# The last two down chunks of a feed-forward layer, token block by token block

## What was changed

Behind each feed-forward layer, TensorE takes the last two down chunks for block 0 and then for block 1, where it took one chunk and then the other. Each `add` on VectorE is followed at once by the scaling of the same block for the next norm. Where a value projection comes first (stick attention and the shared keys and values), the first column chunk's half for block 0 goes ahead of the transposes of block 1, and no warming matmuls run ahead of it. Two of the four key chunks of the second memory layer move from the seam of the first feed-forward layer to the seam between the first memory layer and that feed-forward layer. On VectorE, an attention's `contexts` go ahead of its `shares` or `keeps`. The loops over hidden chunks make fewer turns, and the rest is unrolled. ScalarE's program changes in `meanwhile` alone.

```diff
@@ -348,10 +349,11 @@
                ("meanwhile", mem_k(0) + mem_v(0), mem_k_to + v_to)]
         for l in range(2):
             if l == 1:
-                net += [("meanwhile", mem_k(1), mem_k_to), ("att", "band", qkv_cols, "w_o_att"),
+                net += [("meanwhile", mem_k(1)[2:], mem_k_to[2:]), ("att", "band", qkv_cols, "w_o_att"),
                         ("meanwhile", mem_v(1), v_to)]
-            net += [("cols", mem_q(l), q_to), ("softmax", 4), ("rows", "w_mem_o", l),
-                    ("post",), ("norm", "at"), ("relu_ff", l)]
+            net += [("cols", mem_q(l), q_to), ("softmax", 4), ("rows", "w_mem_o", l)]
+            net += [("meanwhile", mem_k(1)[:2], mem_k_to[:2])] if l == 0 else [("post",), ("norm", "at")]
+            net += [("relu_ff", l)]
         net += [("post",), ("norm", "at")]
         for l in range(2):
             net += [("swiglu", "ffn1", l), ("add", 0.5)]
@@ -698,13 +700,16 @@
             def meanwhile(specs, to, at, behind_rows):
                 then = behind_post(at)
                 post(at, behind_rows)
-                for i in range(len(specs)):
+                n = len(specs)
+                for i in range(n):
                     hi(at.chunk + i + AHEAD)
-                    if i == len(specs) - 1:
+                    if n > 2 and i == n - 1:
                         norm_hi("at", then, Y)
                     copied(i, specs, to, at)
                     if i == 0:
                         norm_guess("at", then)
+                if n == 2:
+                    norm_hi("at", then, Y)
 
             def cols(specs, to, at):
                 for i in range(len(specs)):
...
@@ -1016,8 +1021,9 @@
                         V.tensor_tensor(l[part], tiles(banks[:, 2 * b + k, :], 4), h[part].bitcast(f32),
                                         ALU.subtract).then_inc(at_lo, 1)
 
-            def norm(to, at):
-                norm_scale(to, at)
+            def norm(to, at, behind_add):
+                if not behind_add:
+                    norm_scale(to, at)
                 if to == "out":
                     return
                 if at.chunk == 0:
...
@@ -1048,7 +1054,7 @@
                     if i == n - 1:
                         norm_lo("at", then, Y)
 
-            def add(factor, at):
+            def add(factor, at, then):
                 for b in range(TB):
                     if b == 0:
                         dve.wait_ge(y_ready, at.y)
@@ -1056,6 +1062,7 @@
                         dve.wait_ge(chunk_done, at.chunk)
                     V.scalar_tensor_tensor(x[:, b, :], Y[:, 2 * b:2 * b + 2, :].rearrange(flat), factor, x[:, b, :],
                                            ALU.mult, ALU.add).then_inc(x_ready, 1)
+                    scaled(x[:, b, :], b, then).then_inc(xn_ready, 1)
 
             def cols(first, n, at):
                 for i in range(first, n):
...
@@ -1233,13 +1240,13 @@
                             fold(p)
                     if kind == "band" and j - 1 in TURNS_BEHIND:
                         probs_out(TURNS_BEHIND[j - 1], at)
+                    for k in CONTEXTS_BEHIND.get(j - 1, ()):
+                        contexts(k, at, kind)
                     if p is not None:
                         if kind == "band":
                             shares("band", p, at)
                         else:
                             keeps(p)
-                    for k in CONTEXTS_BEHIND.get(j - 1, ()):
-                        contexts(k, at, kind)
                     lo(at.chunk + j + AHEAD)
 
...
@@ -1409,6 +1416,8 @@
                     pe.wait_ge(at_lo, split + 1)
                 wh, wl = (w[:, n % RING, :].rearrange("p (k c) -> p k c", k=KT) for w in (w_hi, w_lo))
                 for i in range(2):
+                    if i == 1 and between is not None:
+                        norm(between, C, blocks=[1])
                     part = slice(i * P, (i + 1) * P)
                     to = bank[:, i * S:(i + 1) * S]
 
@@ -1445,20 +1454,21 @@
                     elif end:
                         last.then_inc(y_ready, 1)
 
-            def cols(specs, at, some=None):
+            def cols(specs, at, some=None, between=None):
                 for i in range(len(specs)) if some is None else some:
                     kind, src = specs[i][3:]
                     if i >= 4:
                         pe.wait_ge(cols_copied, at.copied + i - 3)
                     h, l = (mem_h, mem_l) if src == "mem" else (at_h, at_l)
-                    col_chunk(at.chunk + i, kind, h, l, C[:, i % 4, :], split=at.turned - 4 if src == "at" and i == 0 else None)
+                    col_chunk(at.chunk + i, kind, h, l, C[:, i % 4, :], split=at.turned - 4 if src == "at" and i == 0 else None,
+                              between=between if i == 0 else None)
 
             def meanwhile(specs, at):
-                n = len(specs)
+                n = len(specs) if len(specs) == 2 else len(specs) - 1
                 pe.wait_ge(cols_copied, at.copied)
-                cols(specs, at, range(n - 1))
+                cols(specs, at, range(n))
                 norm(behind_post(at), Y)
-                cols(specs, at, range(n - 1, n))
+                cols(specs, at, range(n, len(specs)))
 
             def rows(at, some, of=None):
                 def chunk(r, blocks=range(TB)):
...
@@ -1507,23 +1517,35 @@
             def hidden(slot):
                 return [[t[:, slot, k * S:(k + 1) * S] for k in range(2)] for t in (hid_h, hid_l)]
 
-            def relu_ff(at):
+            def relu_ff(at, same):
                 n = at.chunk
 
                 def up(j, t=None):
 
                     col_chunk(n + 2 * j - 1, "T", at_h, at_l, C[:, j % 3, :], t)
 
-                def down(j, t=None, end=False):
+                def down(j, t=None, blocks=range(TB)):
                     pe.wait_ge(hid_lo, at.hid + j + 1 if t is None else t * 3 + (at.hid + j + 1))
-                    row_chunk(n + 2 * N_REL - 1 if end else n + 2 * j + 2, *hidden(j % 3), False, end, t)
-
+                    end = t is None and j == N_REL - 1
+                    row_chunk(n + 2 * N_REL - 1 if end else n + 2 * j + 2, *hidden(j % 3), False, end, t, blocks)
+
+                if same:
+                    pe.wait_ge(cols_copied, at.copied)
                 col_chunk(n, "T", at_h, at_l, C[:, 0, :], split=at.turned - 4)
-                with nc.tensor.Fori(0, (N_REL - 1) // 3) as t:
+                if same:
+                    clear_y(at)
+                turns = (N_REL - 2) // 3
+                with nc.tensor.Fori(0, turns) as t:
                     for j in range(3):
                         up(j + 1, t)
                         down(j, t)
-                down(N_REL - 1, end=True)
+                for j in range(3 * turns, N_REL - 1):
+                    up(j + 1)
+                    if j < N_REL - 2:
+                        down(j)
+                for b in range(TB):
+                    for j in (N_REL - 2, N_REL - 1):
+                        down(j, blocks=[b])
 
             def swiglu(at, same):
                 n = at.chunk
@@ -1533,19 +1555,27 @@
                     col_chunk(n + 3 * j - 1, "T", at_h, at_l, C[:, 2 * (j % 2), :], t)
                     col_chunk(n + 3 * j, "T", at_h, at_l, C[:, 2 * (j % 2) + 1, :], t)
 
-                def down(j, t=None, end=False):
+                def down(j, t=None, blocks=range(TB)):
                     pe.wait_ge(hid_lo, at.hid + j + 1 if t is None else t * 2 + (at.hid + j + 1))
-                    row_chunk(n + 3 * N_GLU - 1 if end else n + 3 * j + 4, *hidden(j % 2), False, end, t)
+                    end = t is None and j == N_GLU - 1
+                    row_chunk(n + 3 * N_GLU - 1 if end else n + 3 * j + 4, *hidden(j % 2), False, end, t, blocks)
 
                 col_chunk(n, "T", at_h, at_l, C[:, 0, :], split=at.turned - 4)
                 if same:
                     clear_y(at)
                 col_chunk(n + 1, "T", at_h, at_l, C[:, 1, :])
-                with nc.tensor.Fori(0, (N_GLU - 1) // 2) as t:
+                turns = (N_GLU - 2) // 2
+                with nc.tensor.Fori(0, turns) as t:
                     for j in range(2):
                         gate_up(j + 1, t)
                         down(j, t)
-                down(N_GLU - 1, end=True)
+                for j in range(2 * turns, N_GLU - 1):
+                    gate_up(j + 1)
+                    if j < N_GLU - 2:
+                        down(j)
+                for b in range(TB):
+                    for j in (N_GLU - 2, N_GLU - 1):
+                        down(j, blocks=[b])
 
             def half_of(t, h):
 
...
@@ -1817,13 +1848,13 @@
 
             pe.wait_ge(ident_in, 16)
             pe.wait_ge(setup, 1)
-            for (s, at), last, after in zip(before, [None] + net, net[1:] + [None]):
+            for i, ((s, at), last, after) in enumerate(zip(before, [None] + net, net[1:] + [None])):
                 if s[0] == "norm" and s[1] != "out":
```

(28 more changed lines are left out.)

## The computation

```python
def first_block(x, mem, norm_gains, ...):
    mem_n = rmsnorm(mem, mem_norm_gain)
    for l in range(DEPTH):                       # DEPTH = 2, x is 1 x 256 x 1024
        g = norm_gains[l]
        h = rmsnorm(x, g[0])
        y = even_mixer(h, ...) if l % 2 == 0 else odd_mixer(h, w_qkv[...], rel_bias[...], w_o_att[...])
        x = x + rmsnorm(y, g[1])
        h = rmsnorm(x, g[2])
        x = x + rmsnorm(memory_cross_attention(h, mem_n, w_mem_q[l], w_mem_kv[l], w_mem_o[l]), g[3])
        h = rmsnorm(x, g[4])
        x = x + rmsnorm(squared_relu_mlp(h, w_ff1[l], w_ff2[l]), g[5])
    return x

def memory_cross_attention(h, mem_n, w_q, w_kv, w_o):
    q = (h @ w_q).reshape(B_, S_, MEM_HEADS, MEM_HEAD_DIM)
    kv = (mem_n @ w_kv).reshape(B_, M, 2, MEM_HEADS, MEM_HEAD_DIM)
    ...

def squared_relu_mlp(h, w1, w2):                 # 1024 -> 4096 -> 1024
    a = jax.nn.relu(h @ w1)
    return (a * a) @ w2

def swiglu(x, w_in, w_out):                      # 1024 -> 2 x 2816 -> 1024
    gate, up = jnp.split(x @ w_in, 2, axis=-1)
    return (jax.nn.silu(gate) * up) @ w_out

def second_block(x, ...):
    h = x
    for layer in range(DEPTH):
        h = h + 0.5 * swiglu(rms_norm(h, ffn1_norm[layer]), ffn1_w_in[layer], ffn1_w_out[layer])
        hn = rms_norm(h, mix_norm[layer])
        if layer < N_A_LAYERS:                   # layer 0: stick-breaking attention
            qkv = (hn @ sb_w_qkv[layer]).reshape(B, S, 3, SB_HEADS, HEAD_DIM)
            o = stick_breaking_attention(qkv[:, :, 0], qkv[:, :, 1], qkv[:, :, 2])
            h = h + o.reshape(B, S, SB_HEADS * HEAD_DIM) @ sb_w_o[layer]
        else:                                    # layer 1: sliding window on shared keys, values
            q = rotary((hn @ swa_w_q[j]).reshape(...), pos)
            o = sliding_window_sink_attention(q, k_shared, v_shared, swa_sinks[j])
            h = h + o.reshape(B, S, SWA_Q_HEADS * HEAD_DIM) @ swa_w_o[j]
        h = h + 0.5 * swiglu(rms_norm(h, ffn2_norm[layer]), ffn2_w_in[layer], ffn2_w_out[layer])
        if layer == N_A_LAYERS - 1:
            kv = (rms_norm(h, kv_norm) @ kv_w).reshape(B, S, 2, SWA_KV_HEADS, HEAD_DIM)
            k_shared, v_shared = rotary(kv[:, :, 0], pos), kv[:, :, 1]
    return rms_norm(h, final_norm)
```

## The kernel as it stood

| | |
|---|---|
| time, median of 3 runs | 1888.31 us (1888.29 to 1888.84) |
| the profiled execution | 1888.25 us, span 1886.5 us |
| TensorE busy | 1838.3 us (97%) |
| VectorE busy | 1022.3 us (54%) |
| ScalarE busy | 855.2 us (45%) |
| mean granted TensorE clock | 0.994 |
| first memory layer: output rows end, first up chunk starts | 257.13 us, 266.94 us |
| TensorE, start of stick attention's output rows: two waits "issue" (band, stick) | 3.4 us, 3.5 us |

### Its profile

How to read it: one execution, slowest core, us unless ns; L and a number is a source line. 1 busy time by engine, 2 the same in 40 slices (tenths; PEclk the granted TensorE clock), 3 DMA queues, 4 the chain that set the end, 5 groups by cost and what they waited for, 6 DMA issues and landing times.

```text
span 1886.5 us, 30104 instructions
## 1 busy us (share of the span) xinstructions
PE 1838.3 (97%) x12718; PEld 1675.1 (89%) x12718; DVE 1022.3 (54%) x1041; ACT 855.2 (45%) x1040; POOL 71.2 (4%) x117
## 2 busy tenths in 40 slices
PE   7999999999999999999999999999999999899998
PEld 6989979999989889998999897899989998779997
DVE  5665454446456464446555544655565555765554
ACT  5535454446555445445333454433343334453333
POOL 1000000000120000000000011000010000110000
PEclk9999999999999999999999999999999999899999
DMA  8616345556556355555555544455555554336552
GB/s 278 205 31 220 129 154 181 186 193 198 162 163 202 104 174 192 185 178 168 181 191 184 161 134 135 148 187 180 193 176 181 192 183 156 112 98 205 187 178 89
DMA packets 224428, 318.51 MB, mean 169 GB/s; under 512 B 5568, under 2 KB 194128, under 8 KB 224352
## 3 DMA queue, kind: packets, MB, share of 16 engines
q1 hardware_dynamic: 219552, 301.48, 48.6%
q0 software_dynamic: 4800, 15.94, 2.7%
HBM read 316.35 MB, written 1.05 MB: 168 GB/s over the span
## 4 chain that ended last, share of the span: by engine, by line
PE 93%; DVE 3%; ACT 2%; issue 1%; DMA 1%; POOL 0%; SPq 0%; DVEq 0%; ACTq 0%
PE C L1429 49%; PE Y L1441 29%; PE Y L1429 7%; DVE xn L1002 1%; ACT xn L631 1%; PE C L1797 1%; PE C L1655 1%; DMA raw<-in_w_in_ab 1%; PE C L1563 1%; PE C L1602 1%; PE Y L1776 1%; PE Y L1610 1%; PE C L1590 0%; PE Y L1580 0%; PE Y L1489 0%
## 5 line engine op out<-in xcount | busy, mean ns | idle before, releaser
L973 DVE TENSOR_TENSOR w_lo<-raw,w_hi 128x2048 fp32r<-128x2048 f32 x284 | 649.5, 2290 | 498.6 <-ACT w_hi L626 498.3
L626 ACT ACTIVATE w_hi<-raw 128x2048 fp32r<-128x2048 f32 x284 | 542.5, 1910 | 371.6 <-PE Y L1441 219.6
L1429 PE MATMUL C<-at_h,w_hi 128*128 128x256 f32 x2160 | 592.0, 284 | 2.6 <-ACT at_h L655 2.6
L1429 PE MATMUL C<-at_h,w_lo 128*128 128x256 f32 x2160 | 590.7, 283 | 0.0
L1429 PE MATMUL C<-at_l,w_hi 128*128 128x256 f32 x2160 | 590.4, 283 | 0.0
L1429 PEld LDWEIGHTS C<-at_h,w_hi 128*128 128x128 f32 x2160 | 405.2, 192 | 7.2 <-issue 4.6
L1429 PEld LDWEIGHTS C<-at_l,w_hi 128*128 128x128 f32 x2160 | 405.3, 192 | 3.0 <-issue 0.5
L1429 PEld LDWEIGHTS C<-at_h,w_lo 128*128 128x128 f32 x2160 | 405.3, 192 | 0.0
L1441 PE MATMUL Y<-w_hi,hid_h 128*128 128x512 f32 x656 | 205.0, 394 | 6.9 <-issue 6.9
L1441 PE MATMUL Y<-w_lo,hid_h 128*128 128x512 f32 x656 | 203.4, 391 | 0.0
L1441 PE MATMUL Y<-w_hi,hid_l 128*128 128x512 f32 x656 | 203.4, 391 | 0.0
(11 more groups left out here) (249 smaller groups left out, 2199.9 us busy)
## 6 DMA issues: line engine op xcount, KB each, us to landing
raw<-in_ffn_w_in SPq DMA_DIRECT2D x88, 1024.0 KB, 5.0
raw<-in_w_ff SPq DMA_DIRECT2D x64, 1024.0 KB, 5.2
raw<-in_ffn_w_out SPq DMA_DIRECT2D x44, 1024.0 KB, 5.0
raw<-in_w_mem_kv SPq DMA_DIRECT2D x16, 1024.0 KB, 5.9
raw<-in_w_qkv SPq DMA_DIRECT2D x12, 1024.0 KB, 5.3
raw<-in_sb_w_qkv SPq DMA_DIRECT2D x12, 1024.0 KB, 5.1
raw<-in_w_in_ab SPq DMA_DIRECT2D x10, 1024.0 KB, 7.9
raw<-in_w_mem_q SPq DMA_DIRECT2D x8, 1024.0 KB, 5.1
```

What stands on the lines that cost most here:

```text
L626: nc.scalar.activation(w_hi[:, n % RING, :], raw[:, n % RAW, :], ACT.Copy).then_inc(hi_split, 1)
L973: V.tensor_tensor(w_lo[:, n % RING, :], raw[:, n % RAW, :], w_hi[:, n % RING, :].bitcast(f32), ALU.subtract).then_inc(lo_split, 1)
L1429: last = mm(to, *passes[k][j], start=step == 0, stop=step == 3 * KT - 1)
```

## Expected

TensorE was taken to bound the kernel, 97% of the span busy, so only seams count. Terms: 4.1 + 7.6 + 1.9 - 3.6 - 1 = +9 us, less 1 for block 0 work; predicted 1896 us, 1886 to 1904.

## On the chip

New time over old: 1.0091, so slower.

The changed kernel takes 1905.36 us (median of 4 runs, 1904.84 to 1906.41) against 1888.3 us in runs beside it: ratio 1.0091, 95% interval 1.0073 to 1.0108, so 17 us slower. Its profiled span is 1903.1 us, 16.6 us over that of before; TensorE's busy time is 4 us less (1833.9 us), its mean granted clock 0.988 instead of 0.994.

What follows compares the result with a forecast made beforehand.

Steps and rivals of the forecast that it cites:

- Main cause: Behind feed-forward layers ScalarE's later split and table load start block 0's squares about 2 us later, block 1's add about 4.
- value seams: Swiglu seams ahead of the two value projections: about 3.8 us lost each, 0.7 us of it waiting for a later split.
- query seam: Seam between a swiglu and the query columns: loses 4.1 us.
- relu seam: Relu seam into the swiglu: no table load there, so it loses 1.9 us.
- Key chunks: Two fill the first memory layer's 9.8 us seam: 16.2 us left there, 14.9 in the other, 3.6 us saved.
- Contexts ahead of shares: In the attentions: saves about 1 us of TensorE's two waits of 3.4 us.
- block 0's earlier work in the attention seams: Block 0 work in the two attention seams: 1 us taken off the forecast sum.
- a split that doesn't hold block 0 back: The other outcome: if ScalarE's split does not delay block 0, each seam gains 1 to 2 us, time 1878 us.

## Review

### Why the prediction fell short, though its cause was right

**Main cause.** The change was forecast to cost 8 us and cost 17. The reason given for it holds: behind each feed-forward layer ScalarE splits a later weight chunk ahead of the squares of block 0, and that split waits for the last down chunk but one, which in the new order ends 2.7 us later. With this split alone moved between the two blocks' squares (the table load behind it came early with that), the kernel took 1887.0 us instead of 1905.4: 18.3 us, more than the whole loss. In the changed kernel's trace block 0's add ended at 1056.05 us (1054.82 + 1.23), and its squares started at 1060.82, right behind the split and the table load. The Trainium skill, page "PSUM — Partial Sum Buffer", section "Engine vs sequencer instructions", says that ScalarE's and VectorE's queues are strict FIFO; this trace agrees, with ScalarE idle for 6.33 us in front of the split, the last 1.55 us of it (1056.05 to 1057.60) with block 0's squares ready behind it.

Two steps of the prediction failed. The seams with a value projection behind them (the value seams below) were put at 3.8 us each, half of what they cost, and the seam from which two key chunks were taken was given no late split at all.

**The query seam and the relu seam: right, but for the clock.** For the seam between a swiglu and the query columns 4.1 us were forecast and 4.9 measured, for the one between the second relu layer and the first swiglu 1.9 and 2.0. That VectorE's new order passes the delay to block 1's add also holds: with both adds ahead of both scalings the kernel took 1894.9 us, and the query seam came to 0.8 us over the kernel before, from 4.9. In the query seam block 1's transposes began 3.9 us later behind the rows, and about 4 was forecast. What came behind them was not in the sum: the clock fell to 0.50 there too (1618 to 1620 us), although this seam had kept its 10 warming matmuls, and the transposes and the first two column chunks took 1.4 us longer, of which a wait that fell away hid half a microsecond.

**The value seams: mis-sized, the largest error.** These are the seams ahead of the stick attention and of the shared keys and values. They were put at 3.8 us each and cost 7.9 and 8.1. Two things were left out. First, the column chunk waits at its head for block 0's low halves, which VectorE makes behind block 1's scaling; the prediction let it wait for ScalarE's second squares alone, behind which come the high halves. Those were written by 1068.23 us (1067.17 + 1.06), the first low halves at 1069.64 (1069.03 + 0.61). TensorE idled 3.52 us in front of them. No run takes this wait away alone; its share is read from the trace. Second, the clock. In these seams, which lost their warming matmuls, the granted clock fell to the lower level:

```profile
1061.00:1065.00 4.00, 0.60 (x3) 0.87 0.00 0
1065.00:1069.00 4.00, 1.37 (x7) 0.50 0.17 49
1069.00:1071.00 2.00, 1.11 (x5) 0.50 0.00 0
1071.00:1073.00 2.00, 2.00 (x11) 0.50 0.00 0
1073.00:1075.00 2.00, 2.00 (x15) 0.71 0.00 0
1075.00:1077.00 2.00, 1.75 (x15) 1.00 0.00 0
```

These are stretches of the changed kernel's seam ahead of the stick attention: us from start to end, length, TensorE's busy us and matmuls, granted clock, DMA share and GB/s. TensorE had idled 4.18 us and then done one group of 8 transposes; at 0.50 (1.2 GHz) the first two groups of 8 matmuls took 2.05 and 1.91 us, where 1.2 and 1.1 are usual. With 10 warming matmuls kept ahead of these seams and 16 more behind block 0's transposes the clock stayed at 1.00 and the kernel took 1902.0 us, 3.3 us less: the clock is 1.9 and 2.2 us of the two seams, and a consequence, since the first column matmul started as late. With the value seams put back to the order of before, warming and all, and the split left ahead, the kernel took 1900.1 us and each of them still lost 5.5 or 5.6 us: the late split was the larger part here too. With the split moved and the new order kept, they still lost 3.5 and 4.2 us: that is the price of the new order by itself, its missing warming included.

**Key chunks: the saving was there, and the split ate it.** Two key chunks of the second memory layer moved from the seam behind the first relu layer to the one behind the first memory layer, which was to win 9.9 us in the one (24.8 us down to 14.9) and lose 6.4 in the other (9.8 us up to 16.2), 3.6 us in all by the prediction, 3.5 by these figures. Measured were 5.5 won and 5.7 lost, so nothing. The prediction counted the late split in four seams and named none for the first relu layer's, where it stands in the same place. With the split moved between the blocks that seam won 9.9 us (58.71 to 48.84), as was forecast for it, against 5.7 lost: 4.2 together. With the split ahead, the time from the start of the last two down chunks to the band attention's first column chunk was 28.5 us instead of 25.6, and the first four column chunks took 24.75 us instead of 23.27, since the clock fell to 0.50 there too. This second part comes and goes: of the five profiled runs with the split ahead, three had it and two, with the same wait of 1.75 us in front of the chunk, did not (23.26 and 23.27 us).

**Contexts ahead of shares: too small.** 1 us was forecast, and the two attentions won 2.8 and 3.8. With that order undone the kernel took 1910.1 us, and both stages had their length of before to 0.02 us. The waits alone fell by more than the forecast, by 2.2 us in the stick attention (3.52 to 1.36) and by 1.2 in the band attention (3.37 to 2.18). The other half is the clock: in this run the next row chunk ran at full rate behind the shorter wait, which is 1.6 us in each attention (7.32 to 5.72 us in the stick attention). In the band attention this half is not sure: with the same wait of 2.18 us three other runs took 7.24 to 7.33 us for that chunk, and there the order is worth about 1.2 us.

**No gain from the blocks' order itself.** 1 us was taken off for block 0's earlier work in the attention seams; none was seen. With the split out of the way and the value seams as of old, the seams into the swiglu, the stick attention, the keys and the queries took 44.16, 39.90, 39.25 and 30.08 us, against 44.20, 39.90, 39.26 and 30.07: with block 0 done early, the start of the next chunk is still set by block 1. That kernel took 1879.6 us (0.9949 of the kernel before), and its span is 9.5 us shorter; what it wins are the contexts (4.9 us) and the key chunks (4.2 us). It lands near the 1878 us that the prediction gave for a split that doesn't hold block 0 back, but that was to come from 1 to 2 us in each seam, and the seams gave nothing.

The terms that moved: value seams 8.3 us more than forecast, key chunks 3.8 more, queries 0.8 more, block 0's work 1 more, contexts 5.6 less; 8 + 8.3 + 3.8 + 0.8 + 1 - 5.6 = 16.3 of the 17 us.

### What to carry to other kernels

Whoever reorders work on one engine should look, in every other engine's program, for what waits on the end of a moved piece and what stands behind that wait, at every place where the pattern occurs. Here one weight split left in front of the squares made the kernel 17 us slower than before; with it moved the kernel was level with the one before (1887.0 us, ratio 0.9991). Where two halves are handed over one by one, as here, it was the chain of the second half that counted, and a wait at the head of the consumer has to be for what the producer can deliver early. A short idle stretch has to be priced with the matmuls behind it that may run at the lower clock, and one profiled run doesn't say whether they always do.

### What was not expected of the hardware

A granted clock of 0.50 or little more came with idle stretches of 4.18 us (seam ahead of the stick attention in the changed kernel) and 4.80 us (the same seam with the split moved); the only work between the rows and the first real matmuls was one group of 8 transposes. In that seam of the kernel before, with warming matmuls in the gap, it stayed at 1.00 throughout. The same warming did not hold it where the blocks came late: with the value seams as of old and the split left ahead it was 0.50 from 1072 to 1074 us, behind an idle stretch of 2.94 us.

In the stick attention the difference between a wait of 3.52 and one of 1.36 us stood ahead of 8 matmuls that took 3.5 us in the kernel before (1165.91 to 1169.37) and 1.9 us in the changed one (1170.66 to 1172.59). The length of a wait doesn't settle it, though: in the band attention the same wait of 2.18 us stood ahead of a row chunk of 5.70 us in three profiled runs and of 7.24 to 7.33 us in three others. What decides between the two the runs don't show.
